# The joined residual of a transformer block: who computes it, how many weight units run in it, and where four small steps stand

**Trace summary.** One profiled execution on the slowest core, in us unless ns is written; L12 is line 12 of the kernel. 1 busy time (PEld: TensorE's weight loads), 2 busy tenths in 40 slices (PEclk: granted clock), 3 DMA queues, 4 the chain that ended last, 5 costly groups with the idle time before them and its releaser, 6 DMA issues. The chain is left out here.

```text
span 937.4 us, 17983 instructions; the slowest of 8 cores (925.3 to 937.4 us)
## 1 busy us (share of the span) xinstructions
PE 813.8 (87%) x5676; PEld 760.3 (81%) x5676; DVE 629.5 (67%) x981; ACT 492.9 (53%) x904; POOL 278.2 (30%) x376
## 2 busy tenths in 40 slices
PE   2797879999999999999787889788966999997993
PEld 0796769798989897979677779677956999997993
DVE  3873347778787878787876385846477877875443
ACT  4673146575757575748468354534445555553330
POOL 0120035263636363636423000600063344330002
PEclk9987989999999999999789989779977888887997
DMA  6660020102010101011203364322322444454531
GB/s 185 212 181 29 12 69 1 46 1 69 1 46 2 46 2 46 2 46 69 64 6 136 89 205 144 104 68 69 113 89 81 169 163 175 159 183 147 163 93 45
DMA packets 32538, 82.74 MB, mean 88 GB/s; under 512 B 3504, under 2 KB 16560, under 8 KB 32448
## 3 DMA queue, kind: packets, MB, share of 16 engines
q1 hardware_dynamic: 32256, 81.07, 26.9%
q0 software_dynamic: 192, 0.53, 0.1%
HBM read 79.49 MB, written 2.11 MB: 87 GB/s over the span
## 5 line engine op out<-in xcount | busy, mean ns | idle before, releaser
L167 PE MATMUL PS<-blk_h_hi,all_res_whi 128*128 128x258 f32 x480 | 149.4, 311 | 25.6 <-DVE blk_h_lo L1357 13.0
L168 PE MATMUL PS<-blk_h_lo,all_res_whi 128*128 128x258 f32 x480 | 146.2, 305 | 0.0
L169 PE MATMUL PS<-blk_h_hi,all_res_wlo 128*128 128x258 f32 x480 | 145.9, 304 | 0.0
L140 ACT ACTIVATE all_res_whi<-all_res_raw 128x1024 fp32r<-128x1024 f32 (+1 forms) x100 | 109.9, 1101 | 35.6 <-PE PS L169 33.4
L167 PEld LDWEIGHTS PS<-blk_h_hi,all_res_whi 128*128 128x128 f32 x480 | 104.1, 217 | 28.3 <-issue 28.0
L1090 DVE TENSOR_TENSOR_SCAN sb_stick<-sb_leave,sb_start 128x514 f32<-128x514 f32 (+1 forms) x71 | 93.0, 1310 | 21.9 <-ACT sb_leave L997 17.1
L168 PEld LDWEIGHTS PS<-blk_h_lo,all_res_whi 128*128 128x128 f32 x480 | 104.6, 218 | 0.2
L169 PEld LDWEIGHTS PS<-blk_h_hi,all_res_wlo 128*128 128x128 f32 x480 | 104.2, 217 | 0.0
L902 POOL COPY sb_left<-sb_stick 128x2 f32<-128x2 f32 (+1 forms) x71 | 17.6, 248 | 210.7 <-DVE sb_stick L1090 210.7
L167 PE MATMUL PS<-all_h_h,all_res_kw_hi 128*128 128x256 f32 x256 | 75.7, 296 | 1.2 <-ACT sb_u L948 1.2
L154 POOL TENSOR_TENSOR all_res_wlo<-all_res_raw,all_res_whi 128x1024 fp32r<-128x1024 f32 x20 | 50.5, 2526 | 80.9 <-ACT all_res_whi L140 80.9
(11 more groups left out here) (335 smaller groups left out, 2564.3 us busy)
## 6 DMA issues: line engine op xcount, KB each, us to landing
all_res_raw<-w_up SPq DMA_DIRECT2D x44, 512.0 KB, 3.7
all_res_raw<-w_down SPq DMA_DIRECT2D x16, 704.0 KB, 4.5
all_res_raw<-w_kv SPq DMA_DIRECT2D x16, 512.0 KB, 3.7
all_x_x<-xT SPq DMA_DIRECT2D x7, 1024.0 KB, 5.4
all_res_raw<-w_out SPq DMA_DIRECT2D x8, 512.0 KB, 4.3
all_res_raw<-w_q SPq DMA_DIRECT2D x8, 512.0 KB, 4.0
all_res_raw<-w_o SPq DMA_DIRECT2D x8, 512.0 KB, 3.3
own_x<-xT SPq DMA_DIRECT2D x8, 192.0 KB, 7.0
```

Source lines behind the costliest of these rows:

```text
L140: self.nc.scalar.activation(hi, self.raw[u % self.RAW][:, 0:n], ACT.Copy).then_inc(self.hi_ready, 1)
L167: nc.tensor.matmul(out, wh, xh, start=start, stop=False)
L168: nc.tensor.matmul(out, wh, xl, start=False, stop=False)
L169: return nc.tensor.matmul(out, wl, xh, start=False, stop=stop)
```

**Old kernel.**

| what | before |
|---|---|
| median of 3 runs | 937.1 us |
| the profiled execution | 938.98 us, its slowest core spans 937.4 us |
| spans of the 8 cores | 925.3 to 937.4 us |
| TensorE / VectorE / ScalarE / GpSimd busy | 813.8 / 629.5 / 492.9 / 278.2 us |
| 681 to 695 us (second ramp, 14 us) | TensorE busy 7.29, VectorE 11.83, GpSimd 7.81 us, granted clock 0.63 |
| 586 to 599 us (first ramp, 13 us) | TensorE busy 6.88, VectorE 11.95, GpSimd 7.40 us, granted clock 0.61 |
| 720 to 840 us (w_up, 120 us) | TensorE busy 119.65 us, granted clock 0.85, 0.81 and 0.81 in its three 40 us |
| DMA engines, mean | 88 GB/s |

**Task.**

```python
def _rms(x):
    xf = x.astype(jnp.float32)
    return xf * lax.rsqrt(jnp.mean(xf * xf, axis=-1, keepdims=True) + EPS)
...
    for l in range(DEPTH):
        h = rmsnorm(x, norm_mix_pre[l])
        y = hybrid_mixer(h, ...)          # ends in mixed @ w_out
        x = x + rmsnorm(y, norm_mix_post[l])      # first join (J1)
        h = rmsnorm(x, norm_xa_pre[l])
        y = memory_cross_attention(h, ...)        # softmax(h @ w_q . k) @ v @ w_o
        x = x + rmsnorm(y, norm_xa_post[l])       # second join (J2)
        h = rmsnorm(x, norm_ffn_pre[l])
        y = conv_gated_ffn(h, ...)        # gelu(conv(h @ up)_g) * conv(h @ up)_u, @ w_down
        x = x + rmsnorm(y, norm_ffn_post[l])
```

**Patch.** Both joins run on VectorE alone, one tile after the other; GpSimd takes the pair sums only when all low parts are out. A third weight unit joins the ramp: from the fifth tile on TensorE runs two tiles of it for each new tile, and the sum of the squares moves behind the fourth unit. Its high part is cast between the root and the tiles, its low part is subtracted in the middle of the tiles. The order of eviction and low part of the weights is swapped ahead of a join. The factor's reciprocal follows its root at once, and the factor is turned before the fifth query unit, not after it. x is restored later: in the first join behind the sixth query unit, in the second near the end of w_up, before its first use by the last eviction. In the w_up loop the high parts are cast one unit earlier, and the low parts of the first two w_down units stand ahead of the last gate. Four one-column activations load ScalarE's function tables at other places (Exp, Sqrt, Gelu, Sqrt).

```diff
--- before.py
+++ after.py
@@ -1307,20 +1307,17 @@
 
-    ON_POOL = (2, 4, 7)
-
     def __init__(self, nc, S, C, tag, bank, sq, R, y, x, post, gain, hi, lo):
         self.nc, self.C, self.bank, self.sq, self.y, self.x, self.post, self.gain = nc, C, bank, sq, y, x, post, gain
         self.hi, self.lo = hi, lo
         self.inverse, self.square_of, self.root_of, self.factor = (R[:, i] for i in range(4))
         sem = lambda n: S.sem(f"{tag}_{n}")
         self.copied, self.squared, self.averaged, self.rooted = sem("copied"), sem("squared"), sem("averaged"), sem("rooted")
-        self.stretched, self.joined = (sem("stretched"), sem("pool_stretched")), (sem("joined"), sem("pool_joined"))
+        self.stretched, self.joined = sem("stretched"), sem("joined")
         self.h_hi, self.h_lo, self.again, self.paired = sem("h_hi"), sem("h_lo"), sem("again"), sem("paired")
         self.root_squared, self.inverted, self.restored = sem("root_squared"), sem("inverted"), sem("restored")
         self.summed, self.floored, self.factor_rooted, self.factored = (
             sem("summed"), sem("floored"), sem("factor_rooted"), sem("factored"))
-        self.mine = [[k for k in range(KD) if k not in self.ON_POOL], list(self.ON_POOL)]
 
     def evict(self, dve, bank, k):
         dve.wait_ge(self.squared, k + 1)
@@ -1343,53 +1340,47 @@
         self.nc.scalar.activation(self.root_of, self.bank[:, 0:T], ACT.Sqrt, bias=self.C["eps"][:, :], scale=1.0 / D)\
             .then_inc(self.rooted, 1)
 
-    def stretch(self, eng, ops, on, i):
-        k = self.mine[on][i]
-        ops.tensor_tensor(self.x[:, k], self.x[:, k], self.root_of, ALU.mult).then_inc(self.stretched[on], 1)
-
-    def add(self, eng, ops, on, i):
-        k = self.mine[on][i]
-        eng.wait_ge(self.stretched[on], i + 1)
-        ops.tensor_tensor(self.y[:, k], self.x[:, k], self.y[:, k], ALU.add).then_inc(self.joined[on], 1)
+    def join(self, dve, k):
+        self.nc.vector.tensor_tensor(self.x[:, k], self.x[:, k], self.root_of, ALU.mult).then_inc(self.stretched, 1)
+        dve.wait_ge(self.stretched, k + 1)
+        self.nc.vector.tensor_tensor(self.y[:, k], self.x[:, k], self.y[:, k], ALU.add).then_inc(self.joined, 1)
 
     def rest(self, dve, k):
         dve.wait_ge(self.h_hi, k + 1)
         self.nc.vector.scalar_tensor_tensor(out=self.lo[:, k], in0=self.y[:, k], scalar=column(self.C, self.gain, k),
                                             in1=f32(self.hi[:, k]), op0=ALU.mult, op1=ALU.subtract).then_inc(self.h_lo, 1)
 
-    def on_vector(self, dve):
+    def on_vector(self, dve, W, upto):
         dve.wait_ge(self.rooted, 1)
         dve.wait_ge(self.copied, KD)
-        done = 0
-        for i, k in enumerate(self.mine[0]):
-            self.stretch(dve, self.nc.vector, 0, i)
-            self.add(dve, self.nc.vector, 0, i)
-            while done < k:
-                self.rest(dve, done)
-                done += 1
-        for k in range(done, KD):
-            self.rest(dve, k)
+        for k in range(KD + 1):
+            if k < KD:
+                self.join(dve, k)
+            if k >= 1:
+                self.rest(dve, k - 1)
+            if k == 3:
+                W.lo(dve, upto)
+
+    def invert(self, dve):
         self.nc.vector.reciprocal(self.inverse, self.root_of).then_inc(self.inverted, 1)
 
     def on_pool(self, pool):
-        pool.wait_ge(self.rooted, 1)
-        pool.wait_ge(self.copied, KD)
-        for i in range(len(self.mine[1])):
-            self.stretch(pool, self.nc.gpsimd, 1, i)
-            self.add(pool, self.nc.gpsimd, 1, i)
-        self.nc.gpsimd.tensor_tensor(self.square_of, self.root_of, self.root_of, ALU.mult).then_inc(self.root_squared, 1)
+        pool.wait_ge(self.h_lo, KD)
         for k in range(0, KD, 2):
             pool.wait_ge(self.again, k + 2)
             self.nc.gpsimd.tensor_tensor(self.sq[:, k], self.sq[:, k], self.sq[:, k + 1], ALU.add).then_inc(self.paired, 1)
+        pool.wait_ge(self.rooted, 1)
+        self.nc.gpsimd.tensor_tensor(self.square_of, self.root_of, self.root_of, ALU.mult).then_inc(self.root_squared, 1)
+
+    def restore(self, pool):
         pool.wait_ge(self.inverted, 1)
-        pool.wait_ge(self.joined[0], len(self.mine[0]))
+        pool.wait_ge(self.joined, KD)
         for k in range(KD):
             self.nc.gpsimd.tensor_tensor(self.x[:, k], self.y[:, k], self.inverse, ALU.mult).then_inc(self.restored, 1)
 
     def cast(self, act):
         for k in range(KD):
-            on = int(k in self.ON_POOL)
-            act.wait_ge(self.joined[on], self.mine[on].index(k) + 1)
+            act.wait_ge(self.joined, k + 1)
             self.nc.scalar.activation(self.hi[:, k], self.y[:, k], ACT.Copy, scale=column(self.C, self.gain, k)).then_inc(self.h_hi, 1)
             self.nc.scalar.activation(self.sq[:, k], self.y[:, k], ACT.Square).then_inc(self.again, 1)
 
@@ -1446,6 +1437,7 @@
         z = M["z"]
         keep, before = S.sb("keep", [P, NC]), S.sb("before", [P, LT, NC - 1])
         peak, total, scales = S.sb("peak", [P, 2, TN]), S.sb("total", [P, 2, TN]), S.sb("scales", [P, 2, TN])
+        first = S.sb("first", [P, 1])
 
         lru_in, keep_in, yg_in, sg_in, x_in = sem("lru_in"), sem("keep_in"), sem("yg_in"), sem("sg_in"), sem("x_in")
         NM = Norm(nc, S, C, "nm", [PS[:, 6], PS[:, 7]], T, sq, R, ((0, PAIRS), (PAIRS, LT)))
@@ -1504,6 +1496,10 @@
             @block.scalar
             def _(act):
 
+                def table(function):
+
+                    nc.scalar.activation(first[:, :], C["eps"][:, :], function)
+
                 def values(g):
                     act.wait_ge(W.used, KU + 2 * g + 2)
                     for t in range(MT):
@@ -1527,6 +1523,7 @@
                     act.wait_ge(W.used, OUT + n + 1)
                     J1.square(PS[:, n % 2, 0:T], n)
                 J1.root(act)
+                W.hi(act, QUERY + 3)
                 J1.cast(act)
 
@@ -1559,9 +1556,10 @@
                 query(1)
                 query(2)
                 J1.factor_root(act)
+                table(ACT.Exp)
                 query(3)
+                exponent(0)
                 query(4)
-                exponent(0)
                 query(5)
                 p_cast(0)
                 exponent(1)
@@ -1573,6 +1571,7 @@
                 read(1)
                 p_cast(2)
                 exponent(3)
+                table(ACT.Sqrt)
                 W.hi(act, BACK + 3)
                 read(2)
                 p_cast(3)
@@ -1582,6 +1581,7 @@
                     act.wait_ge(W.used, BACK + n + 1)
                     J2.square(PS[:, n % 2, 0:T], n)
                 J2.root(act)
+                W.hi(act, UP + 3)
                 J2.cast(act)
 
@@ -1595,10 +1595,11 @@
 
                 W.hi(act, UP + 4)
                 J2.factor_root(act)
+                table(ACT.Gelu_apprx_tanh)
                 for i in range(FT):
                     for half in range(2):
                         u = 2 * i + half
-                        W.hi(act, UP + u + 3)
+                        W.hi(act, UP + u + 4)
                         act.wait_ge(zed, u + 1)
                         if i >= 2:
                             act.wait_ge(gated if half == 0 else a_lo, i - 1)
@@ -1656,10 +1658,10 @@
                 W.lo(dve, OUT + 2)
                 values(3)
                 for n in range(KD):
+                    W.lo(dve, OUT + n + 3)
                     J1.evict(dve, PS[:, n % 2, 0:T], n)
-                    W.lo(dve, OUT + n + 3)
                 dve.wait_ge(x_in, 16)
-                J1.on_vector(dve)
+                J1.on_vector(dve, W, QUERY + 3)
 
                 def query(n):
@@ -1714,14 +1716,15 @@
                 query(1)
                 query(2)
                 J1.floor(dve, PS[:, 6])
+                J1.factor_invert(dve)
                 query(3)
-                J1.factor_invert(dve)
-                query(4)
                 scale()
                 peaks(0)
                 normalize(0)
+                query(4)
+                p_rest(0)
                 query(5)
-                p_rest(0)
+                J1.invert(dve)
                 peaks(1)
                 normalize(1)
                 query(6)
@@ -1741,9 +1744,9 @@
                 for n in range(KD):
                     if n == 0:
                         dve.wait_ge(J1.restored, KD)
+                    W.lo(dve, BACK + n + 3)
                     J2.evict(dve, PS[:, n % 2, 0:T], n)
-                    W.lo(dve, min(BACK + n + 3, UP + 2))
-                J2.on_vector(dve)
+                J2.on_vector(dve, W, UP + 3)
 
                 def low(u):
@@ -1791,11 +1794,17 @@
                     taps(i, 1)
                     if i >= 1:
                         rest(i - 1)
+                    if i == FT - 4:
+                        J2.invert(dve)
+                for u in range(2):
+                    W.one(dve, nc.vector, DOWN + u)
                 gate(FT - 1)
                 rest(FT - 1)
```

(40 more changed lines are left out.)

**Effect.** Slower: a run takes 2.7% more time than it did.

The changed kernel takes 962.78 us in the median of 5 runs, against 937.1 us before; the ratio is 1.0266 with a 95% interval of 1.0247 to 1.0285. It is slower by 2.7%. Its profiled execution took 962.78 us, the slowest core spans 961.2 us, and all eight lie between 952.2 and 961.2 us.

The account below looks back on a forecast made before the run. TensorE was taken to bound the stage, idling only at joins, first softmax, w_down switch and last norm. Gains of 6 + 0.5 + 2.5 + 1.3 + 2.5 = 12.8 us, less 1.8 us for clock, gave 926 us, range 920 to 933 us.

Parts of the forecast that it names:

- the one wait behind the second ramp: Unit 4's 7.82 us wait for GpSimd's low part: cast 2.5 us earlier, but average one unit later, leaving 0.5 us gain.
- 3 us were expected to be saved at each join: Ramps of both joins: 3 us counted of a possible 4 to 5 at each, 6 us together, with unit 2 done inside.
- strongest rival: Ramps: TensorE stays at half clock, 72 matmuls take 15.5 us, each ramp loses some 3 us, 940 us; slower had chance 0.05.
- 2 us that were expected: Start of the ramps: with the join on VectorE alone, the first low part comes about 2 us earlier.
- The wait for the softmax: First softmax's turn, 5.2 us of waits in all: earlier factor and table loaded ahead take away 2.5 us.
- The wait at w_down: Switch to w_down: low parts moved ahead of the last gate take 1.3 us of the 6.0 us wait.
- The late restore: Restoring x later: 1.8 us of VectorE in a loop where TensorE sets the pace, costing nothing.
- The 1.8 us set aside for a lower clock: Whole kernel: 1.8 us taken off the summed gain for a lower clock in the fuller stretches.
- The table load of 1.28 us: Last norm's root and second join's root: a table load leaves each path, 2.5 us together.
- 2.6 us were forecast for w_down and the last root: Last stage: 1.3 us off the w_down wait and a 1.28 us table load off the last root's path.

**Why the prediction was wrong.**

The prediction was 926 us, 11 us faster than before. The kernel takes 962.78 us, 25.7 us more than the 937.1 us before, a ratio of 1.0266 with 1.0247 to 1.0285.

**The main cause is one line that the prediction counted as a gain.** In the w_up loop ScalarE casts the high part of each weight unit one unit earlier. The prediction took this only as an earlier end of the one wait behind the second ramp, worth 2.5 us of which 0.5 would stay. It gave the loop itself no term: of another move it said that VectorE's extra work costs nothing "in a loop where TensorE sets the pace". That is the step that failed. With that line put back alone the changed kernel took 944.09 us, a ratio of 1.0019, and the loop of w_up (from the first to the last scaling of a unit by the factor, mean of the eight cores) fell from 158.0 to 135.7 us; with that line alone added to the kernel before it took 963.16 us, 1.0240, and the loop grew from 136.4 to 155.5 us.

The prediction did not ask what the cast releases. It releases GpSimd's subtraction of 2.44 us. Before, the cast ran beside a pair of VectorE's taps (the multiply-adds of the convolution) and ended as they did (762.50 and 762.62 us), and so served as a timer that kept GpSimd off them. Once the cast is early, GpSimd starts with the release by VectorE's own low part, 0.29 us after VectorE has started two dependent taps, and the pair takes 3.02 us in place of 1.07 us. Nor did TensorE set the pace in the kernel before, on four of its eight cores: where the granted clock was 1.00, VectorE and its wait for ScalarE made the round of 6.26 us, 0.87 us of it a delay by GpSimd. On the four cores at a clock of 0.81 TensorE made it 6.40 us. In the changed kernel the delay is 1.95 us and the round 7.34 us: 1.08 us more of each, against the cores at 1.00. GpSimd has 20 such subtractions, so by this estimate they make 21.6 of the 22.3 us that the one line costs in the loop. With the early cast kept and only GpSimd's start held until the first pair of taps was over, the loop took 141.2 us and the kernel 949.35 us, so 16.8 of the 22.3 us between 158.0 and 135.7 us come by the collision; whether the other 5.5 us belong to the early cast itself or to the added wait is not shown.

The Trainium skill, page SBUF — State Buffer, section SBUF: two separate sides, says that VectorE and GpSimd share one port pair as an exclusive lock, which an instruction of VectorE with two SBUF inputs and one of GpSimd that reads SBUF can't hold together, so that the second blocks until the first has ended. The trace shows durations and not the lock, and they agree: the taps read two SBUF tensors, and the pair grows by 1.95 us against a GpSimd instruction of 2.44 us, which began 0.29 us after it; the VectorE scaling that reads PSUM and one SBUF tensor took 0.43 us beside GpSimd, as it does alone.

**The third unit in the ramp costs where 3 us were expected to be saved at each join.** The prediction had the danger as its strongest rival: TensorE at half clock, 72 matmuls at 0.215 us. It gave a slower kernel a chance of 0.05, though the profile before showed a granted clock of 0.61 and 0.63 in both ramps. The runs show that the clock stayed at 0.50 to 0.56 over the first 10 us of the ramp. Units 0 to 2 were done 16.6 and 16.5 us after the root in the two joins, where before the change it was 19.0 and 18.8 us, so 2.3 to 2.4 us of the 3 us did come at this point. But they do not come from the third unit: with it behind the ramp again, units 0 to 2 were done after 16.3 and 16.5 us. So it won nothing, nor did the ramp itself grow by 3 us as the rival had it. The loss came behind the ramp, where the prediction charged no cost to the first join. TensorE waited 2.16 us before the fourth unit in the first join, for VectorE to read a unit out of PSUM, and 1.55 us in the second, for the weights, and the average of the squares started 23.2 and 21.0 us after the root in place of 16.3 and 16.5 us. With the early cast undone and two units in each ramp the kernel took 929.35 us, a ratio of 0.9885, and the stretches with the joins were 11.0 us shorter than with three.

**The join on VectorE alone came out as a gain, as was forecast.** Alone, its multiply took 0.42 us and its add 0.43 us, where beside GpSimd they took 0.87 and 0.76 us. TensorE waited 3.12 us for the first low part instead of 5.33 us in the first join, 2.2 us less against 2 us that were expected; in the second join it was 3.12 instead of 6.08 us, of which 1.28 us is the table load below. With the early cast and the third unit taken out, the stretches from the first root to the first scaling were 6.6 us shorter than before the change (91.4 and 21.7 against 95.5 and 24.2 us). That holds the moved factor and the tables as well; they were not run apart.

**The smaller terms.** The wait behind the second ramp was sized rightly: the early cast alone took it from 7.82 to 5.25 us, 2.6 us for the 2.5 us of the prediction. In the changed kernel it was 8.13 us, so the later average took more than all of it, and the 0.5 us did not stay. The wait for the softmax, of which 2.5 us should go, stayed as it was in the changed kernel (5.2 and 5.1 us in all) and fell to 4.1 us with two units in the ramp; the earlier turn of the factor added a wait of 1.0 us for its reciprocal. The wait at w_down fell from 6.2 to 5.7 us in the mean of the eight cores, not by 1.3 us. The late restore cost nothing that shows, as forecast: with the early cast undone the loop took 135.7 us, as on the cores at full clock before. The 1.8 us set aside for a lower clock were not needed in the loop, where the clock was 1.00 on all eight cores of the changed kernel. The table load of 1.28 us left the path of both roots, as forecast: the second join's root and the last norm's start 0.92 and 0.91 us after the average.

The Trainium skill, page ScalarE: Activation LUTs, section What ACT_TABLE_LOAD costs, gives 1283 ns for the load and 1380 ns of drain on top. The trace agrees on the load, but before the change the last root came 2.19 us after the average (0.90 of waiting, 1.28 of load), so only 1.28 us were there to win, and that counts here.

The last stage as a whole gained 3.3 us in the mean of the cores, where 2.6 us were forecast for w_down and the last root; on the four cores whose clock was 1.00 in the loop before, it gained 1.5 us (90.1 to 88.6 us), so part of the 3.3 us is the lower clock of the other four before.

The changes add up: 22.3 us lost by the early cast in the loop (158.0 less 135.7) and 1.3 us behind it (88.2 less 86.9), 11.0 us by the third unit and the later average, and 11.7 us won by the rest (the run with both undone against before: 4.1 us between the two roots, 2.5 us from the second root to the first scaling, 0.6 us in the loop, 4.5 us behind it) give 22.9 us. These four stages grew by 22.7 us and the eight cores' mean span by 22.6 us.

**What to carry to other kernels.**

Before an operation is moved earlier, look up what it releases: an early cast on one engine can let a second engine start on top of a third, and the order that looked like slack was keeping them apart. Where VectorE and GpSimd work in one loop, line GpSimd's long instruction up with the stretches in which VectorE waits or reads PSUM, and hold it there by what releases it; here the later cast did this better than an added wait (a loop of 135.7 against 141.2 us). Which engine sets the pace of a loop is to be read on a core at full clock too: the slowest core can be slow by its clock, and then shows TensorE as the limit where the other cores do not. Work that is put into a gap of TensorE is to be counted at the clock that the profile shows in that gap, and with the slots and the followers that it holds up.

**What the runs showed that was not expected.**

In one execution of the kernel before, the two dies ran the same loop at two granted clocks, and it made little difference. From the stretches of the w_up loop, core 1 and core 5 of the kernel before, then the changed kernel (columns: stretch, its length, busy time of PE, PEld, DVE, ACT, POOL, granted clock, DMA share, GB/s):

```profile
740.00:840.00 100.00, 99.96 (x750) 99.75 (x749) 78.88 (x141) 57.12 (x94) 38.11 (x15) 0.81 0.49 168
```

```profile
740.00:840.00 100.00, 95.69 (x766) 92.61 (x764) 82.99 (x142) 57.84 (x94) 40.85 (x16) 1.00 0.51 173
```

```profile
740.00:860.00 120.00, 96.02 (x769) 93.16 (x770) 102.44 (x146) 60.08 (x97) 39.24 (x17) 1.00 0.44 141
```

Cores 0 to 3 had a clock of 0.81 with TensorE 98 to 100% busy, cores 4 to 7 a clock of 0.99 to 1.00 with 90 to 96%; in the changed kernel all eight had 1.00 with 80 to 82%. The same matmuls take longer at the lower clock, which fills TensorE; what set the clock of the one die is not shown here. A clock lower by a fifth made the loop only 1.5 us longer (137.1 to 137.2 against 135.6 to 135.7 us), because at the full clock VectorE held TensorE back. With the early cast undone and two units in the ramp, TensorE was 95% busy on the slowest core at a clock of 1.00, and the loop took 135.8 us. So "TensorE is always busy", read on the slowest core, did not mean that VectorE had room for 1 us more in a round.
